# Splitting expert weights into high and low parts: one instruction for two chunks in place of one for each

## What was changed

ScalarE's copies and VectorE's subtractions for the weights take two chunks (2048 columns) in one instruction. Each waits until both chunks are free (or both high parts are there) and then raises its semaphore by two. Loads, matmuls and the splits of x and of hidden are as they were.

```diff
--- before.py
+++ after.py
@@ -1692,7 +1692,7 @@
             return engine.value_load(table[0:1, row, bass.ds(j, 1)], min_val=low, max_val=high)
 
         def raw_chunk(slot, k):
-            return gu_raw[:, bass.ds(slot, 1), k, :].rearrange("p a b -> p (a b)")
+            return gu_raw[:, bass.ds(slot, 1), k:k + PIECE, :].rearrange("p a b c -> p (a b c)")
 
         def blocks(engine, but=0):
 
@@ -1852,20 +1852,21 @@
 
             def split_gate_up(e, slot, j):
 
-                for k in range(DC):
-                    if k % PIECE == 0:
-                        act.wait_ge(gu_landed[k // PIECE], 16 * (e + 1))
+                for k in range(0, DC, PIECE):
+                    act.wait_ge(gu_landed[k // PIECE], 16 * (e + 1))
                     if j is not None:
-                        act.wait_ge(gu_chunk_done, DC * j + (k + 1))
-                    nc.scalar.copy(gu_hi[:, k, :], raw_chunk(slot, k)).then_inc(gu_high_ready, 1)
+                        act.wait_ge(gu_chunk_done, DC * j + (k + PIECE))
+                    nc.scalar.copy(gu_hi[:, k:k + PIECE, :].rearrange("p a b -> p (a b)"), raw_chunk(slot, k)
+                                   ).then_inc(gu_high_ready, PIECE)
 
             def split_down(e, j):
-                for c in range(EC):
-                    if c % PIECE == 0:
-                        act.wait_ge(down_landed[c // PIECE], 16 * (e + 1))
+                for c in range(0, EC, PIECE):
+                    act.wait_ge(down_landed[c // PIECE], 16 * (e + 1))
                     if j is not None:
-                        act.wait_ge(down_chunk_done, EC * j + (c + 1))
-                    nc.scalar.copy(down_hi[:, c, :], down_raw[:, c, :]).then_inc(down_high_ready, 1)
+                        act.wait_ge(down_chunk_done, EC * j + (c + PIECE))
+                    nc.scalar.copy(down_hi[:, c:c + PIECE, :].rearrange("p a b -> p (a b)"),
+                                   down_raw[:, c:c + PIECE, :].rearrange("p a b -> p (a b)")
+                                   ).then_inc(down_high_ready, PIECE)
 
             def split_x(j):
                 act.wait_ge(x_transposed, j + 1)
@@ -1984,14 +1985,17 @@
                 return tt(out, raw, high.bitcast(F32), ALU.subtract)
 
             def split_gate_up(e, slot):
-                for k in range(DC):
-                    dve.wait_ge(gu_high_ready, DC * e + (k + 1))
-                    low(gu_lo[:, k, :], raw_chunk(slot, k), gu_hi[:, k, :]).then_inc(gu_low_ready, 1)
+                for k in range(0, DC, PIECE):
+                    dve.wait_ge(gu_high_ready, DC * e + (k + PIECE))
+                    low(gu_lo[:, k:k + PIECE, :].rearrange("p a b -> p (a b)"), raw_chunk(slot, k),
+                        gu_hi[:, k:k + PIECE, :].rearrange("p a b -> p (a b)")).then_inc(gu_low_ready, PIECE)
 
             def split_down(e):
-                for c in range(EC):
-                    dve.wait_ge(down_high_ready, EC * e + (c + 1))
-                    low(down_lo[:, c, :], down_raw[:, c, :], down_hi[:, c, :]).then_inc(down_low_ready, 1)
+                for c in range(0, EC, PIECE):
+                    dve.wait_ge(down_high_ready, EC * e + (c + PIECE))
+                    low(down_lo[:, c:c + PIECE, :].rearrange("p a b -> p (a b)"),
+                        down_raw[:, c:c + PIECE, :].rearrange("p a b -> p (a b)"),
+                        down_hi[:, c:c + PIECE, :].rearrange("p a b -> p (a b)")).then_inc(down_low_ready, PIECE)
 
             def split_x(j):
                 dve.wait_ge(x_high_ready, j + 1)
```

## What the kernel has to compute

```python
# D_MODEL 1024, D_EXPERT 512, MOE_BLOCK 128, SEQ 2048, TOP_K 2, N_EXPERTS 32
    xin = hf[buf_tok].reshape(n_blocks, MOE_BLOCK, d)
    def expert_block(args):
        xb, e = args
        return (jax.nn.silu(xb @ w_gate[e]) * (xb @ w_up[e])) @ w_down[e]
    yb = lax.map(expert_block, (xin, block_expert))
    out = jnp.zeros((t, d), h.dtype).at[buf_tok].add(
        yb.reshape(rows, d) * buf_g[:, None].astype(h.dtype))
```

## Where the time went without the edit

| | |
|---|---|
| median of 3 runs | 2015.69 us (2011.1 to 2016.18) |
| profiled execution, its own time | 2018.69 us |
| its span in the profile | 2017.0 us |
| busy PE / DVE / ACT | 1666.5 / 1340.6 / 986.0 us |
| 1400 to 1500 us: busy PE / DVE / ACT | 99.24 / 58.17 / 55.54 us of 100 |
| L1984 gate_up_lo, down_lo on DVE | 256 + 128 instructions, 293.7 + 150.5 us |
| L1860 gate_up_hi, L1868 down_hi on ACT | 256 + 128 instructions, 247.6 + 132.1 us |

### Its profile

How to read it: one execution, slowest core, us unless ns; L and a number is a source line. 1 busy time by engine, 2 the same in 40 slices (tenths; PEclk the granted TensorE clock), 3 DMA queues, 4 the chain that set the end, 5 groups by cost and what they waited for, 6 DMA issues and landing times. The chain is left out here.

```text
span 2017.0 us, 28119 instructions
## 1 busy us (share of the span) xinstructions
PE 1666.5 (83%) x8080; PEld 1317.9 (65%) x8081; DVE 1340.6 (66%) x1992; ACT 986.0 (49%) x1542; POOL 265.8 (13%) x291
## 2 busy tenths in 40 slices
PE   3999879964999999973899999999999999994000
PEld 2777558842667777763688888888888888883000
DVE  5578769952567777763759676846476455482987
ACT  2213452234676777612658565746366454472221
POOL 0000001000001111111200000100011000011765
PEclk9999879985999999975899999999999999997555
DMA  7658552338233333216859987777669567559664
GB/s 296 228 185 286 184 218 69 100 94 336 84 105 105 105 105 105 91 56 261 331 200 382 362 335 290 294 281 290 237 218 385 197 248 283 187 190 327 217 213 156
DMA packets 136275, 435.36 MB, mean 216 GB/s; under 512 B 12577, under 2 KB 64033, under 8 KB 107540
## 3 DMA queue, kind: packets, MB, share of 16 engines
q1 hardware_dynamic: 111204, 349.69, 46.7%
q0 software_dynamic: 16944, 57.96, 8.5%
q10 hardware_dynamic: 8064, 26.92, 3.4%
HBM read 349.27 MB, written 87.34 MB: 216 GB/s over the span
## 5 line engine op out<-in xcount | busy, mean ns | idle before, releaser
L1984 DVE TENSOR_TENSOR gate_up_lo<-gate_up_raw,gate_up_hi 128x1024 fp32r<-128x1024 f32 x256 | 293.7, 1218 | 14.6 <-ACT gate_up_hi L1860 14.4
L1860 ACT CAST gate_up_hi<-gate_up_raw 128x1024 fp32r (+1 forms) x256 | 247.6, 1049 | 36.8 <-DMA gate_up_raw<-in_w_gate_up 33.7
L469 PE MATMUL proj_bank<-x_hi,w_hi 128*128 128x512 f32 x448 | 182.6, 408 | 22.4 <-DVE w_lo L581 16.0
L470 PE MATMUL proj_bank<-x_lo,w_hi 128*128 128x512 f32 x448 | 178.2, 398 | 0.0
L471 PE MATMUL proj_bank<-x_hi,w_lo 128*128 128x512 f32 x448 | 178.2, 398 | 0.0
L1796 PE MATMUL psum_gate<-gate_up_hi,x_hi 128*128 128x512 f32 x392 | 158.4, 404 | 13.7 <-DVE x_lo L1984 9.8
L1810 PE MATMUL psum_y<-down_hi,h_hi 128*128 128x512 f32 x392 | 158.6, 405 | 7.4 <-DVE h_lo L1984 7.4
L1984 DVE TENSOR_TENSOR down_lo<-down_raw,down_hi 128x1024 fp32r<-128x1024 f32 x128 | 150.5, 1218 | 9.2 <-ACT down_hi L1868 5.8
L647 DVE SCALAR_TENSOR_TENSOR conv<-y_win,cw,conv 128x1008 f32<-128x1008 f32 (+1 forms) x120 | 154.0, 1283 | 3.0
L1797 PE MATMUL psum_gate<-gate_up_lo,x_hi 128*128 128x512 f32 x392 | 154.3, 394 | 0.0
L1798 PE MATMUL psum_up<-gate_up_hi,x_hi 128*128 128x512 f32 x392 | 154.0, 393 | 0.0
(11 more groups left out here) (284 smaller groups left out, 3488.2 us busy)
## 6 DMA issues: line engine op xcount, KB each, us to landing
gate_up_raw<-in_w_gate_up SPq DMA_DIRECT2D x128, 1024.0 KB, 9.9
down_raw<-in_w_down SPq DMA_DIRECT2D x64, 1024.0 KB, 6.6
expert_outputs<-y_rows ACTq DMA_DIRECT2D x49, 512.0 KB, 6.7
x_raw<-in_ada_w SPq DMA_DIRECT2D x16, 1024.0 KB, 4.8
w_raw<-in_w_in SPq DMA_DIRECT2D x28, 512.0 KB, 5.7
x_raw<-in_xT SPq DMA_DIRECT2D x16, 512.0 KB, 10.0
q_kept<-q_stage SPq DMA_DIRECT2D x32, 256.0 KB, 2.8
q_tile<-q_kept SPq DMA_DIRECT2D x16, 512.0 KB, 4.1
```

The source lines that it names most:

```text
L469: mm(bank[:, :], w_hi[side][:, k, :], x_hi[m][:, k, :], start=(k == 0), stop=False)
L470: mm(bank[:, :], w_hi[side][:, k, :], x_lo[m][:, k, :], start=False, stop=False)
L1860: nc.scalar.copy(gu_hi[:, k, :], raw_chunk(slot, k)).then_inc(gu_high_ready, 1)
L1984: return tt(out, raw, high.bitcast(F32), ALU.subtract)
```

## Forecast, written ahead of the run

TensorE bounds the experts, waiting slightly on the ScalarE-VectorE chain to x_lo. Ten no-slack blocks' 15 us plus 4 to 5 us in others, about 1 us at the first expert, less 3 or 4 us shared: about 17 us slower, 2032 us, range 2019 to 2042.

## Timing with the edit

The kernel now needs 1.4% more time.

The changed kernel takes 2043.11 us, the kernel before 2015.93 us in the same comparison: a ratio of 1.0139, 95% interval 1.012 to 1.0158, slower by 27 us. The profiled execution took 2044.64 us, with a span of 2042.9 us.

A forecast was written before the change was run, and what follows sets the result against it.

The forecast's parts named there:

- the price of the blocks that had slack: Eight or ten blocks splitting both kinds of weights, with about 1 us of slack, lose about half a microsecond each, 4 to 5 us.
- Fewer instructions buy nothing: Between 1000 and 1800 us TensorE is over 99% busy, so fewer ScalarE and VectorE instructions gain nothing unless TensorE waits for them.
- The last down copy and the first subtraction each come 0.95 us later: On the chain to x_lo, each waits for two chunks, 0.95 us more apiece; net, x_lo comes 1.5 to 1.6 us later.
- four fewer starts: VectorE's gate and up subtractions go from eight to four instructions, saving about 0.3 us on the chain to x_lo.
- Ten blocks have no slack: Some ten blocks, where TensorE already waited about 0.35 us for x_lo, lose 1.5 us each, 15 us.
- Blocks that split one kind only: Blocks splitting only down or only gate and up weights have over 1.5 us of slack.
- Blocks that follow one another share a delay: Successive blocks may share one delay, which takes 3 or 4 us off the summed loss.
- The predicted other side: VectorE's last subtraction limits, pairs run at bare column rate, ten waits vanish: 2012 us; faster by over 0.3% got 0.03.

## Looking back

### Why the prediction was right on the direction and short on the size

The forecast was 2032 us, about 17 us slower; the kernel took 2043.11 us against 2015.93, 27 us slower.

The main cause: TensorE sets the pace of the experts, 17.73 us a block, and a chain through ScalarE and VectorE had at most 0.7 us of slack (what it could spare before TensorE waits) in the 18 blocks that split both kinds of weights for new experts. An engine that waits for two chunks instead of one hands over later. Merging two chunks into one instruction so lengthened that chain by 1.5 us, and TensorE waited in 17 of the 18 blocks, 26 us more in sum. With four of the six merged instructions per expert and engine kept, but single chunks where the chain passes (the first two gate and up chunks, the last two down chunks), the kernel was at 2017.59 us against 2014.96, not distinguishable from before. With everything merged and 1.9 to 3.3 us of register reads taken off the same chain, it took 2009.13 us against 2015.84, and no block stalled. So it is the latency of the hand-over, not the wide instruction by itself and not the work.

The step that failed is the price of the blocks that had slack: 4 to 5 us forecast, 12.7 us measured. Point by point:

- Fewer instructions buy nothing, because TensorE is busy over 99%: right. VectorE saved 11 us of busy time over both kinds of weights and ScalarE 19 us (293.7 + 150.5 to 287.2 + 145.7, and 247.6 + 132.1 to 238.3 + 122.3), and the kernel was slower by 27 us.
- The last down copy and the first subtraction each come 0.95 us later, four fewer starts give 0.3 us back, so x_lo is 1.5 to 1.6 us later: right in kind, a little large. The two hand-overs grew by 0.86 us each, the subtractions shrank from 9.17 to 8.90 us, 1.45 us net. With VectorE alone put back to single chunks the kernel took 2048.15 us, 5 us more than with both merged; its chain is 0.27 us longer in each block.
- Ten blocks have no slack and lose 1.5 us each, 15 us: right, a little large. They lost 13.2 us.
- Eight or ten others have about 1 us of slack and lose half a microsecond each, 4 to 5 us: this is the term that failed. Eight such blocks lost 12.7 us. Their slack was between 0 and 0.7 us, 0.4 us on average, and, the larger part, the chain grew by more than the copies. Between the y_rows store and h_hi ScalarE reads three table entries into registers, which these views show only as idle time, "issue". In the eight blocks that took 2.17 us on average before and 2.85 us in the changed kernel; in one of them 1.89 and 3.33. The prediction took that stretch as a constant. Had it been one, the eight would have lost about 7 us (an estimate: each block's gap before less 1.06 us, 8.8 us in sum, less the 1.4 us of a shared delay and the 0.2 us that they lost before), so some 5 of the 12.7 us are longer reads. In the three kernels in which the merged down copy makes ScalarE reach the reads later, they took 2.85 us (all merged), 3.17 us (down weights alone) and 2.86 us (VectorE in single chunks) in these blocks; in the three others 2.17 us (before), 2.23 us (gate and up weights alone) and 2.40 us (single chunks where the chain passes). The ten blocks without slack had 3.14 us there already, which is why they had none, and behaved as forecast.
- Blocks that split one kind only have enough slack: right. None of them stalled.
- Blocks that follow one another share a delay, which takes 3 or 4 us off: right in kind, too large, because it happened once. Only once do three blocks that split both kinds stand in a row. The first stalled by 1.54 us; the second had a gap of 2.48 us, by which it would have stalled by 1.42 us, and took 17.73 us, since its chain starts at the down product, ahead of the place where the first stall holds TensorE up. With the down weights alone merged, and with VectorE in single chunks, the same block took 17.73 and 17.77 us between two stalled ones. Most other stalled blocks stand two apart, where nothing is shared.
- Not foreseen: TensorE's granted clock was 0.66 and 0.71 in two windows of 5 us right behind stalls, the lower of its two levels (1.2 and 2.4 GHz) for part of them, 3.2 us in that execution. Other stalls of the same length, 1.15 and 0.62 us, were not followed by it, and no such window was seen between 1000 us and 1825 us in the traces of the other merged variants.
- The predicted other side (the ten small waits vanish, 2012 us) did not come. It was not a matter of how fast the wide instructions run: the waits vanished, and the kernel was 6.7 us faster, only with the reads off the chain.

That the gap is the three reads is shown: moved, it is 0.05 us. What makes them slower is not shown. The DMA rate in the gap does not tell: in the kernel before it was 421 GB/s in one of 1.89 us and 401 GB/s in one of 3.15 us. Nor does the place in the block alone: in the kernel before, reads that began 2.15 us after TensorE's transposes of hidden took anything from 1.87 to 3.28 us. The Trainium skill ("DMA: Bandwidth & Descriptors", section "Latency and other measured facts") gives a tensor_load a floor of about 600 ns. If each read is such a load, three would be 1.8 us by that figure, an estimate; the shortest gap in these two kernels is 1.87 us, so the trace does not go below it.

The Trainium skill ("VectorE: DVE Perf Modes", section "The TRN2 errata — SBUF-src ops pay a fixed extra latency per instruction") says that a large tile pays the SBUF latency once where many small ones pay it each time. The trace agrees, 8.90 us for four wide subtractions against 9.17 us for eight, and shows how little that is beside 0.86 us of later start.

### What to carry to other kernels

When two engines hand chunks to a third, the first and the last chunk of a batch set the latency and the middle ones the rate: if you merge, keep the edges small. The step from narrow to wide costs as well (0.40 us of waiting for the first wide copy here), and with the edges small nothing was gained either. Before merging, measure in every block, not in one, how much slack the chain has to the engine that sets the pace, and look for its stalls under every instruction that the chain releases, not only the last. Look in the source for what stands between two instructions with an unexplained gap: here three register reads, 1.9 to 3.3 us together, stood on the chain, and moving them to where the engine waited anyway was worth more (34 us, 2043.11 to 2009.13) than the merge cost (27 us).

### What the runs showed of the hardware

- Three register reads from an SBUF table on ScalarE took between 1.87 and 3.34 us together in the kernel before and the changed one, in all blocks but the last, and up to 3.49 us with the down weights alone merged. These views show them only as "issue" idle time ahead of the next instruction. Moved elsewhere, they left a gap of 0.05 us.
- Float32 copies to fp32r with 2048 columns on ScalarE follow each other at 1.81 us (7.33 us for four, the last one counted at its 1.91), those with 1024 at 0.95 us (7.70 us for eight): merging made this engine faster by 5%.
- After stalls of 1.8 us in sum TensorE twice ran at its lower clock for some microseconds (0.66 and 0.71 granted in windows of 5 us), and mostly did not.
